# Four feed-forward layers: the last but one gate pair as whole products, the last pair's up tiles behind its gate

**Trace summary.** One profiled execution on the slowest core, in us unless ns is written; L12 is line 12 of the kernel. 1 busy time (PEld: TensorE's weight loads), 2 busy tenths in 40 slices (PEclk: granted clock), 3 DMA queues, 4 the chain that ended last, 5 costly groups with the idle time before them and its releaser, 6 DMA issues. The chain is left out here.

```text
span 2429.4 us, 32740 instructions
## 1 busy us (share of the span) xinstructions
PE 2341.9 (96%) x13084; PEld 1940.1 (80%) x13084; DVE 1573.3 (65%) x2644; ACT 1012.3 (42%) x1650; POOL 278.8 (11%) x235
## 2 busy tenths in 40 slices
PE   8999999999998999999999899989999989999898
PEld 6888788887886667888878788878777767888786
DVE  5664577765337775766754688884348876888833
ACT  5332343334245664433333444442234554444421
POOL 1210010000014552000001200000112221000000
PEclk9999999999999999999999899989999999999899
DMA  4122123323241111223232123223221102322232
GB/s 154 53 87 70 61 87 105 104 80 108 92 142 56 41 40 61 87 96 105 94 110 81 56 93 104 96 77 101 93 93 61 44 18 87 105 97 97 74 103 74
DMA packets 59914, 205.67 MB, mean 85 GB/s; under 512 B 7953, under 2 KB 8209, under 8 KB 59505
## 3 DMA queue, kind: packets, MB, share of 16 engines
q1 hardware_dynamic: 57456, 193.37, 23.8%
q0 software_dynamic: 2304, 10.19, 1.3%
HBM read 201.44 MB, written 2.10 MB: 84 GB/s over the span
## 5 line engine op out<-in xcount | busy, mean ns | idle before, releaser
L624 DVE TENSOR_TENSOR weight_lo<-weight_raw,weight_hi 128x1024 fp32r<-128x1024 f32 (+3 forms) x284 | 356.6, 1258 | 299.8 <-ACT weight_hi L592 299.2
L641 PE MATMUL bank<-x_hi,weight_hi 128*128 128x512 f32 x1120 | 462.3, 413 | 14.0 <-DVE weight_lo L624 10.3
L642 PE MATMUL bank<-x_hi,weight_lo 128*128 128x512 f32 x1120 | 446.1, 398 | 0.0
L643 PE MATMUL bank<-x_lo,weight_hi 128*128 128x512 f32 x1120 | 445.9, 398 | 0.0
L592 ACT ACTIVATE weight_hi<-weight_raw 128x1024 fp32r<-128x1024 f32 (+3 forms) x284 | 289.0, 1018 | 370.2 <-PE bank L643 195.1
L641 PEld LDWEIGHTS bank<-x_hi,weight_hi 128*128 128x128 f32 x1120 | 212.6, 190 | 81.7 <-issue 22.7
L643 PEld LDWEIGHTS bank<-x_lo,weight_hi 128*128 128x128 f32 x1120 | 212.2, 189 | 51.3
L642 PEld LDWEIGHTS bank<-x_hi,weight_lo 128*128 128x128 f32 x1120 | 213.2, 190 | 47.4 <-issue 3.1
L759 POOL TENSOR_TENSOR square_sum<-square_sum,square 128x512 f32<-128x512 f32 x54 | 79.2, 1467 | 1344.8 <-ACT square L750 1343.2
L1003 PE MATMUL bank<-x_hi,weight_hi 128*128 128x256 f32 x528 | 148.5, 281 | 0.9 <-DVE ffn_d_gate L1095 0.2
L1004 PE MATMUL bank<-x_hi,weight_lo 128*128 128x256 f32 x528 | 148.3, 281 | 0.0
(11 more groups left out here) (533 smaller groups left out, 5520.4 us busy)
## 6 DMA issues: line engine op xcount, KB each, us to landing
weight_raw<-in_weights SPq DMA_DIRECT2D x332, 512.0 KB, 3.4
weight_raw<-in_weights SPq DMA_DIRECT2D x32, 384.0 KB, 3.0
nsa_bias<-in_alibi POOLq DMA_DIRECT2D x8, 512.0 KB, 4.0
residual<-in_x SPq DMA_DIRECT2D x8, 256.0 KB, 5.1
cmp_w<-in_cmp_w POOLq DMA_DIRECT2D x1, 2048.0 KB, 7.7
out<-weight_raw SPq DMA_DIRECT2D x6, 256.0 KB, 2.1
weight_raw<-in_weights SPq DMA_DIRECT2D x4, 304.0 KB, 2.9
ret_decay<-in_ret_decay POOLq DMA_DIRECT2D x1, 1024.0 KB, 5.1
```

The costliest lines, as they stand in the source:

```text
L624: e.tensor_tensor(k.w_lo[s % SLOTS][:, 0:n * c], k.raw_unit(u)[:, 0:n * c], k.w_hi[s % SLOTS][:, 0:n * c].bitcast(F32), SUB).then_inc(k.S[ ...
L641: e.matmul(bank, hi[:, i, :], x_hi[at], start=(at == 0), stop=False)
L642: e.matmul(bank, lo[:, i, :], x_hi[at], start=False, stop=False)
L643: product = e.matmul(bank, hi[:, i, :], x_lo[at], start=False, stop=(at == p.tiles - 1))
```

**Starting point.**

| | us |
|---|---|
| median of three runs | 2432.53 (2432.17 to 2436.81) |
| the profiled execution | 2431.22 |
| its span | 2429.4 |
| TensorE busy | 2341.9 (96%) |
| VectorE busy | 1573.3 (65%) |
| ScalarE busy | 1012.3 (42%) |
| mean granted clock of TensorE, share of full | 0.985 |

**Reference program.**

```python
def _conv_ffn(x, w_up, conv_w, conv_b, w_down):
    s = x.shape[1]
    g, u = jnp.split(x @ w_up, 2, axis=-1)
    half = FFN_CONV // 2
    gp = jnp.pad(g, ((0, 0), (half, half), (0, 0)))
    gc = conv_b
    for j in range(FFN_CONV):
        gc = gc + conv_w[j] * gp[:, j:j + s]
    act = jax.nn.gelu(gc.astype(jnp.float32), approximate=False).astype(x.dtype)
    return (act * u) @ w_down
```

**Patch.** In each of the four layers pair 9 (`PLAIN`) is no longer multiplied in quarters. Its two gate tiles are whole products like up tiles, 48 matmuls of 512 columns in place of 84 of 256, into two banks of the ring. VectorE multiplies each by the row (`plain_tile`) straight into `gate`. The blocks at the end are now up 9, gate 8, whole gate 9, gate 10, up 10, outputs, where they were up 9, gate 8, up 10, gate 9, gate 10, outputs. The other engines' orders follow: pair 9 is opened and closed within gate 10, and the work behind gate 10 is dealt out along up 10.

```diff
+PLAIN = HPAIRS - 2
+QUARTERED = [j for j in range(HPAIRS) if j != PLAIN]
...
-    return [("up", 0)] + [block for j in range(HPAIRS) for block in ([("up", j + 1)] if j + 1 < HPAIRS else []) + [("gate", j)]]
+
+    pairs = [block for j in range(PLAIN) for block in (("up", j + 1), ("gate", j))]
+    return [("up", 0)] + pairs + [("plain", PLAIN), ("gate", HPAIRS - 1), ("up", HPAIRS - 1)]
...
+def plain_units(stage):
+
+    matrix, layer = ("ffn_w_gate_up", FFNS.index(stage)) if stage in ("ffn_a", "ffn_b") else ("ffn_w_up_2", FFNS.index(stage) - 2)
+    return [feature_units(matrix, layer, P * (PLAIN + HPAIRS * (1 - i)), KT) for i in range(2)]
...
             act_split(k, e, w, f.first[j] + n + 2)
+            if n == 0 and j > PLAIN:
+                tap_gate(PLAIN)
...
+                e.activation(k.normed[:, QUARTERED.index(j) % 2, :], f.bank(k, 0)[:, :], ACT.Copy).then_inc(k.S["snapped"], 1)
+            if n == 0 and j > PLAIN:
+                open_gate(PLAIN)
...
+    for plain in f.plain:
+        run(act_feature(k, e, w, plain))
+    gate(HPAIRS - 1)
+    feature(HPAIRS - 1, 0)
     w.wait_ge(k.S["units_used"], f.filled[HPAIRS - 1, 2])
     w.wait_ge(k.S["weight_lo_ready"], f.made[HPAIRS - 1, 4])
...
+    high(EARLY_PAIRS)
+    tap_gate(HPAIRS - 1)
+    high(EARLY_PAIRS + 1)
+    high(EARLY_PAIRS + 2)
+    open_gate(HPAIRS - 1)
+    feature(HPAIRS - 1, 1)
+    for j in range(EARLY_PAIRS + 3, HPAIRS):
         high(j)
...
             dve_split(k, e, w, f.first[j] + n + 2)
+            if n == 0 and j > PLAIN:
+                plain_tile(1)
+                if chained:
+                    convolve(PLAIN)
+            if n == 1 and j > PLAIN:
+                close(PLAIN)
         fourth_bank(j)
...
+    def plain_tile(i):
+        w.wait_ge(k.S["units_used"], f.plain[i].done)
+        w.wait_ge(k.S["row_ready"], ROW_OF[stage] + 1)
+        w.wait_ge(k.S["opened"], middle + PLAIN)
+        w.wait_ge(k.S["middle_by_dve"], f.by_dve(PLAIN - 1, "row"))
+        e.tensor_tensor(f.gate[:, T * i:T * (i + 1)], k.bank[f.plain[i].bank][:, :], row, MUL).then_inc(k.S["bank_read"], 1)
...
+    run(dve_feature(k, e, w, f.plain[0]))
+    dve_sum(k, e, w, f, HPAIRS - 1, 7)
+    dve_sum(k, e, w, f, HPAIRS - 1, 4)
+    plain_tile(0)
+    run(dve_feature(k, e, w, f.plain[1]))
+    gate(HPAIRS - 1)
+    feature(HPAIRS - 1, 0)
+    low(EARLY_PAIRS)
+    if chained:
+        convolve(HPAIRS - 1)
+    low(EARLY_PAIRS + 1)
+    low(EARLY_PAIRS + 2)
+    feature(HPAIRS - 1, 1)
+    for j in range(EARLY_PAIRS + 3, HPAIRS):
+        if j == HPAIRS - 2:
             close(HPAIRS - 1)
...
         low(j)
+    dve_outputs(k, e, w, stage)
```

More of the change, by code:

```diff
@@ L144, in stage_units @@
         return [u for units in projections for u in units]
-    first = [units for kind, j in fast_blocks() for units in (projections[2 * j:2 * j + 2] if kind == "up" else [gate_units(stage, j)])]
+    first = [units for kind, j in fast_blocks() for units in (
+        projections[2 * j:2 * j + 2] if kind == "up" else plain_units(stage) if kind == "plain" else [gate_units(stage, j)])]
     return [u for units in first + projections[2 * HPAIRS:] for u in units]
@@ L226, in __init__ @@
                 self.fast[stage] = Fast(stage)
-                blocks = [block for kind, j in fast_blocks() for block in (projections[2 * j:2 * j + 2] if kind == "up" else [("gate", j)])]
+                blocks = [block for kind, j in fast_blocks() for block in (
+                    projections[2 * j:2 * j + 2] if kind == "up" else [("plain", u) for u in plain_units(stage)] if kind == "plain" else [("gate", j)])]
                 projections = blocks + projections[2 * HPAIRS:]
@@ L265, in __init__ @@
                     continue
+                if kind == "plain":
+                    p.bank, p.before = at % ring, on_bank.get(at % ring, 0)
+                    at += 1
+                    self.fast[stage].plain.append(p)
+                    if len(self.fast[stage].plain) == 2:
+                        for read in self.fast[stage].plain + self.projections[stage][2 * PLAIN:2 * PLAIN + 2]:
+                            count += 1
+                            read.evacuated = count
+                            on_bank[read.bank] = count
+                    continue
                 self.projections[stage].append(p)
@@ L272, in __init__ @@
                     p.before = on_bank.get(p.bank, 0)
-                    if stage in FAST and len(self.projections[stage]) <= 2 * HPAIRS:
+                    if stage in FAST and len(self.projections[stage]) <= 2 * HPAIRS - 2:
                         continue
@@ L480, in __init__, with place @@
         self.taps_from = sum(4 if s in ("ffn_a", "ffn_b") else 4 + 2 * HPAIRS for s in FAST[:self.number])
-        self.unit, self.first, self.made, self.read, self.filled = {}, {}, {}, {}, {}
+        self.unit, self.first, self.made, self.read, self.filled, self.plain = {}, {}, {}, {}, {}, []
+    def place(self, j):
+        return len(QUARTERED) * self.number + QUARTERED.index(j)
     def summed(self, j, i):
-        return len(SUMS) * (HPAIRS * self.number + j) + SUMS.index(i) + 1
+        return len(SUMS) * self.place(j) + SUMS.index(i) + 1
     def copied(self, j):
-        return HPAIRS * self.number + j + 1
+        return self.place(j) + 1
     def by_dve(self, j, what):
-        return (3 * HPAIRS + KT) * self.number + 3 * j + ("sum", "last", "row").index(what) + 1
+        return KT * self.number + 3 * self.place(j) + ("sum", "last", "row").index(what) + 1
     def bank(self, k, n):
@@ L592, in act_split, with preceding @@
     e.activation(k.w_hi[s % SLOTS][:, 0:n * c], k.raw_unit(u)[:, 0:n * c], ACT.Copy).then_inc(k.S["weight_hi_ready"], 1)
+def preceding(j, by=1):
+    return QUARTERED[QUARTERED.index(j) - by]
 def quarter(split, part):
@@ L1014, in pe_fast @@
             continue
+        if kind == "plain":
+            for p in f.plain:
+                run(pe_feature(k, e, w, p, by_tile(k.x_hi), by_tile(k.x_lo), k.S["x_lo_ready"], X_FROM[stage]))
+            continue
         for i in range(2):
@@ L1043, in open_gate @@
             for i in range(2):
+                if j == PLAIN:
+                    w.wait_ge(k.S["bank_read"], f.plain[i].evacuated)
+                else:
+                    w.wait_ge(k.S["middle_by_dve"], f.by_dve(j, "row"))
                 tile, at = j + HPAIRS * (1 - i), slice(T * i, T * (i + 1))
@@ L1102, in second_bank @@
             w.wait_ge(k.S["opened"], middle + j)
-            w.wait_ge(k.S["bank_read"], f.read[j - 1, 4])
-            w.wait_ge(k.S["middle_by_dve"], f.by_dve(j - 1, "row"))
+            w.wait_ge(k.S["bank_read"], f.read[preceding(j), 4])
+            w.wait_ge(k.S["middle_by_dve"], f.by_dve(preceding(j), "row"))
         add(f.second[:, :], 6, f.kept(k, j, 1))
```

80 lines of the change are left out of this document (32 added, 48 removed).

**After the run.** Faster: a run takes 1.2% less time than it did.

| | us |
|---|---|
| before, median of four runs beside it | 2434.47 |
| the change, median of four runs | 2405.18 (2401.67 to 2407.94) |
| ratio | 0.9879, interval 0.9858 to 0.9899 |
| forecast | 2406.3, range 2400 to 2413 |
| its profiled execution | 2407.94, span 2406.1 |

The kernel is 29.3 us faster. Timed once more in another job it took 2404.3 against 2433.4 (0.9883, 0.9864 to 0.9902).

The account below looks back on a forecast made before the run. TensorE, busy 96% of the span, was taken as the bound, gaining only by less work or waiting. Layer terms -9.22, -9.16, -3.18 and -4.64 gave -26.2 us, so 2406.3 from 2432.53; range 2400 to 2413.

Parts of the forecast that it names:

- step 1: TensorE's matmul work, gate 10 to first output: 36.54 us a layer against 35.15, whole products costing 1.39 more.
- step 3: Gate 10 in the first two layers, without a convolution: banks free in time, no wait; -3.18 and -4.64 us.
- step 4: Gate 10 in the last two layers: old 5.85 us stall gone, new 3.0 us wait at the fourth fill.
- step 5: First output: 11.24 us of up tiles cover VectorE's lows, so 4.41 us of wait disappear.
- step 6: TensorE's clock: a fall behind the new wait in each of the last two layers, 1.5 us each.
- step 7: SyncE's load queue and GpSimd: order and count of loads hold, nothing added to GpSimd; costed at nothing.
- The sum: All four layers' stretches from the whole pair's end to the second output: -9.22, -9.16, -3.18 and -4.64, together -26.2 us.
- The clock stays up: Last two layers: same waits, no clock fall in one or both, 1.5 to 2.9 us less, 2403.4 to 2404.8; chance 0.25.
- Short or absent: Gate 10's new wait: VectorE reaches the second bank earlier, up to 3.0 + 1.5 us a layer less, 2397.3; chance 0.06.
- The old wait: Gate 10, last two layers: copy and bank late, 5.85 + 1.9 us instead of 2.99 + 1.5, 2412.8; chance 0.14.
- Slower: All four layers: pair 9's opening still holds gate 10, waits stay, whole products add 5.56 us, 2438.1; chance 0.03.

Follow-up runs that it names:

- the kernel without a wait in its end parts: Against the change, last two layers: splits of fourth fill and first up tile made ahead, second bank read before close(9); median 2397.62 us.

**Why the prediction was right.**

**Work (step 1).** Layers without a wait took 36.51 us for 36.54 forecast. In layer 1 the whole pair runs from 518.32 to 529.56 and gate 10 from 529.56 to 539.42, 11.24 against 9.86, so whole products cost 1.38 for the 1.39 forecast. The estimate of 1.19 from the Trainium skill's page "TensorE: Matmul & The Clock Gate", section "Wait — 56ns, not 53.3ns?", is short of the trace.

**Layers one and two (step 3).** No wait, as worked out; -3.21 and -4.67 for -3.18 and -4.64. In layer 1 VectorE has read the second bank 7.79 us after gate 10's start for 7.81 forecast, and TensorE wants it at 8.44. One detail on the way was wrong: VectorE makes two lows there and not four, and stands 2.41 us before the low of the fourth fill. It cost nothing, since ScalarE's chain is the longer one.

**The new wait (step 4).** Right in place, releaser and chain: 2.91 to 2.94 us by start times for 2.99. Against gate 10's start the forecast had the convolution's end at 7.06, the bank read at 11.41 and TensorE going on at 11.43; they are 7.03, 11.29 and 11.35. The copy of the bank came 0.16 ahead of need for the 0.1 forecast. What the step didn't see is that the wait has two holders, the weights' split behind the GELU and the bank's read behind `close(9)`, and that neither has to stand there.

**The first output (step 5).** No wait, and the run with whole products alone shows that it is the 11.24 us of up tiles that do it. In the fourth layer the last `low` ends at 2276.1, and TensorE comes to pair 10 at 2283.8.

**The clock (step 6).** A fall behind a wait of 3 us was rightly expected, but the certainty was too great. The clock fell behind three of the four waits in two profiles. Beyond work and wait these three end parts hold 1.40, 1.64 and 1.64 us and the fourth 0.15, so a fall costs 1.25 to 1.5 for the 1.5 taken. Behind none of the waits of 1.0 to 1.6 us in the three kernels with one or both links moved does the excess pass 0.2. The step expected a clock near 0.5 behind the wait; the means over the first 4 us are 0.63 to 0.68. In the fourth layer the matmuls of 256 columns go on 0.12 us apart for 1.2 us before they are 0.21 apart.

**The queues (step 7).** Costed at nothing, and none of TensorE's rows in the end parts is released by a load.

**The sum.** -26.2 forecast for the end parts, -26.4 found. The medians are 29.3 and 29.1 apart; the pooling stage alone moved by 1.9 us between two profiles of one kernel, and so the 3 us between the end parts and the medians can't be put down to the change. That the median itself came within 1.1 us of the forecast (2405.18 for 2406.3) is partly luck: the change took off 3.1 us more than forecast, and the median of before, with a fourth run, was 1.9 higher than the one that the forecast started from.

**The rivals.** *The clock stays up* came true in part, as told. *Short or absent* didn't, though moving the steps in the two queues makes it so: 2397.6, for the rival's 2397.3. *The old wait* didn't: the margin held in both profiles, at 0.13 to 0.16. *Slower*: the mechanism exists, as the kernel with the up tiles alone behind shows (5.83 and 5.30 us in ScalarE's queue and a time above before's), but it needs two gates with nothing long between them.

**What to carry to other kernels.**

A costlier form of a step can pay when it leaves the engine that waits something long to do while a chain on the other engines ends: here 1.39 us more matmul time a layer brought a net 0.9 to 4.9 us a layer alone, and 3.2 to 9.4 with the up tiles laid behind it. Where a wait is left, list everything that stands ahead of its releaser in each in-order queue and ask of each whether it must be there; two holders show up as one wait, and taking away one gives only its share. And lay the work that the tail needs as cover (here the up tiles) where the next consumer would otherwise wait, not where it merely fits.

**What was not expected of the hardware.**

After one and the same wait of 2.76 us TensorE's granted clock stayed at 1.00 in one layer and fell to a mean of 0.68 over the next 4 us in another, in a single execution. Shorter waits differ as well: of six of 1.82 to 1.99 us (two before, four with the up tiles behind and all pairs in quarters) three were followed by a fall and three were not. Nothing in these rows tells the two kinds apart.

The eight runs of the change spread from 2401.5 to 2407.9, the four of the kernel without a wait in its end parts from 2396.0 to 2398.6. That fewer falls of the clock are the reason fits, but wasn't shown, since only a profile tells where the clock fell.
